# Three reorderings in an encoder layer: a copy at the end of attention, the first gate and up product, and the final norm

**Profile.** How to read it: one execution, slowest core, us unless ns; L and a number is a source line. 1 busy time by engine, 2 the same in 40 slices (tenths; PEclk the granted TensorE clock), 3 DMA queues, 4 the chain that set the end, 5 groups by cost and what they waited for, 6 DMA issues and landing times.

```text
span 696.3 us, 11485 instructions; the slowest of 8 cores (686.3 to 696.3 us)
## 1 busy us (share of the span) xinstructions
PE 668.7 (96%) x4586; PEld 616.3 (89%) x4586; DVE 392.4 (56%) x661; ACT 400.0 (57%) x633; POOL 235.0 (34%) x144
## 2 busy tenths in 40 slices
PE   6999999999999999999979999899999999999994
PEld 6998999999999999999757888787999999999994
DVE  2564663666584737896388888537633333333334
ACT  4685774757675746885567777655533333333332
POOL 1001402253433444200543032045455555554450
PEclk9898999999998999989999999998988998888898
DMA  8852532626262345337301001065465555555511
GB/s 207 252 193 77 149 116 76 185 92 200 78 201 92 126 140 153 104 94 234 115 1 60 1 16 48 0 155 209 151 188 174 181 159 177 168 172 176 182 61 61
DMA packets 29156, 90.88 MB, mean 131 GB/s; under 512 B 6064, under 2 KB 8240, under 8 KB 27824
## 3 DMA queue, kind: packets, MB, share of 16 engines
q1 hardware_dynamic: 28960, 90.16, 41.4%
q10 hardware_dynamic: 144, 0.00, 0.0%
HBM read 84.91 MB, written 5.24 MB: 129 GB/s over the span
## 4 chain that ended last, share of the span: by engine, by line
PE 86%; DVE 8%; ACT 2%; DMA 1%; issue 1%; POOL 1%; SPq 0%; DVEq 0%; ACTq 0%
PE ps_gu L80 6%; PE ps_gu L82 6%; PE ps_gu L81 6%; PE ps_gate L80 5%; PE ps_gate L82 5%; PE ps_gate L81 5%; PE ps_value L80 4%; PE ps_value L82 4%; PE ps_value L81 4%; PE ps_pv L1528 3%; PE ps_y L2243 3%; PE ps_y L2244 3%; PE ps_y L2245 3%; PE ps_t L1515 3%; DVE half_max L1830 2%; PE ps_kv L81 2%
## 5 line engine op out<-in xcount | busy, mean ns | idle before, releaser
L2065 POOL TENSOR_TENSOR gu_lo<-w_chunk,gu_hi 128x1024 fp32r<-128x1024 f32 x44 | 107.1, 2455 | 96.3 <-ACT gu_hi L2076 96.3
L80 PE MATMUL ps_gu<-hT_hi,gu_hi 128*128 128x256 f32 x352 | 103.3, 293 | 0.4 <-POOL gu_lo L2065 0.3
L82 PE MATMUL ps_gu<-hT_hi,gu_lo 128*128 128x256 f32 x352 | 103.1, 293 | 0.0
L81 PE MATMUL ps_gu<-hT_lo,gu_hi 128*128 128x256 f32 x352 | 103.1, 293 | 0.0
L461 POOL TENSOR_TENSOR w_half_lo<-w_raw,w_half_hi 128x1024 fp32r<-128x1024 f32 x20 | 50.1, 2529 | 105.2 <-ACT w_half_hi L527 105.2
L80 PE MATMUL ps_gate<-hT_hi,w_half_hi 128*128 128x256 f32 x288 | 82.4, 286 | 0.0
L82 PE MATMUL ps_gate<-hT_hi,w_half_lo 128*128 128x256 f32 x288 | 82.2, 285 | 0.0
L81 PE MATMUL ps_gate<-hT_lo,w_half_hi 128*128 128x256 f32 x288 | 82.2, 285 | 0.0
L80 PEld LDWEIGHTS ps_gu<-hT_hi,gu_hi 128*128 128x128 f32 x352 | 72.1, 205 | 1.8 <-issue 1.0
L81 PEld LDWEIGHTS ps_gu<-hT_lo,gu_hi 128*128 128x128 f32 x352 | 72.1, 205 | 0.8
L82 PEld LDWEIGHTS ps_gu<-hT_hi,gu_lo 128*128 128x128 f32 x352 | 72.1, 205 | 0.0
(11 more groups left out here) (290 smaller groups left out, 1813.3 us busy)
## 6 DMA issues: line engine op xcount, KB each, us to landing
w_chunk<-in_w_gate_up SPq DMA_DIRECT2D x44, 512.0 KB, 4.7
w_raw<-in_w_halves SPq DMA_DIRECT2D x35, 512.0 KB, 6.8
w_chunk<-in_w_down SPq DMA_DIRECT2D x22, 512.0 KB, 3.9
x_row<-in_x_slots SPq DMA_DIRECT2D x16, 512.0 KB, 4.2
xT<-in_xT_slots SPq DMA_DIRECT2D x7, 1024.0 KB, 7.0
w_out_raw<-in_w_out SPq DMA_DIRECT2D x8, 512.0 KB, 5.0
w_raw<-in_w_i SPq DMA_DIRECT2D x4, 512.0 KB, 6.4
v_split_scratch<-v_stage SPq DMA_DIRECT2D x8, 256.0 KB, 2.3
```

Of the source, the lines that this page charges most:

```text
L80: nc.tensor.matmul(out, s_hi(k), m_hi(k), start=(k == 0), stop=False)
L81: nc.tensor.matmul(out, s_hi(k), m_lo(k), start=False, stop=False)
L82: last = nc.tensor.matmul(out, s_lo(k), m_hi(k), start=False, stop=(k == steps - 1))
L2065: nc.gpsimd.tensor_sub(lo, raw[i % RING][:, :], f32(hi)).then_inc(lo_pool, 1)
```

**Timings so far.**

| what | number |
| --- | --- |
| time | 695.45 us, median of 2 runs (693.8 to 697.1) |
| profiled execution, its own time | 698.21 us |
| its span on the core of the profile (core 1, the slowest of 8) | 696.3 us |
| spans of all cores | 686.3 to 696.3 us |
| busy: TensorE, VectorE, ScalarE, GpSimd | 96%, 56%, 57%, 34% |
| chain that ended last: TensorE, VectorE, ScalarE | 86%, 8%, 2% |
| mean granted clock of TensorE on that core | 0.939 |
| granted clock from 444 to 451 us | 0.76 |
| granted clock from 466 to 482 us | 0.82 |
| granted clock from 482 to 495 us | 1.00 |

**Computes.**

```python
mix = jnp.concatenate([o_hg, o_att], axis=-1)           # o_att = rmsnorm(softmax attention)
x = x + jnp.einsum('ble,ed->bld', mix, w_out[l])
h2 = _rmsnorm(x, norm2_w[l])
gate, up = jnp.split(jnp.einsum('bld,df->blf', h2, w_gate_up[l]), 2, axis=-1)
x = x + jnp.einsum('blf,fd->bld', jax.nn.silu(gate) * up, w_down[l])
...
return _rmsnorm(x, final_norm_w)
```

**Change tried.** At the last unit of attention, ScalarE's first half of the exponentials comes ahead of the last rounding of the unit before, and the copy of a pair's products comes from the next unit to the place behind that first half. The order ends as exponentials (first half), copy, rounding, exponentials (second half); before it was rounding, exponentials, exponentials, and the copy in the next unit.

In the projection, the attention's part of tile 1's second half is cut in two, and the transposes of tile 1's first half go in between. The first gate and up product is taken by steps: its columns 0 to 3 of the contraction for the gate half, the transposes of tile 1's last half, columns 0 to 3 for the up half, then columns 4 to 7 of both. ScalarE rounds one weight chunk ahead of each turned half of tile 1, and VectorE splits tile 1's first half ahead of the last residual add.

In the final norm, GpSimd multiplies the second half row with the weights, ScalarE scales it by the inverse root and starts its store on its own queue; VectorE and SyncE keep the first half row.

```diff
@@ attention, TensorE
-        def project_attention(pe, t, j):
+        def project_attention(pe, t, j, part=None):
+            middle = (EARLY_K + KD) // 2
             pe.wait_ge(mix_lo, t + 1)
-            for k in range(EARLY_K, KD):
+            for k in range(EARLY_K if part != 1 else middle, KD if part != 0 else middle):
...
@@ attention, ScalarE, in the loop over units
-                    if u in (5, 7):
+                    if u in (5, 7) and more:
                         take_products(4 * t + u // 2 - 2, u // 2 - 2, 0 if first else fill(t, 3))
...
                         round_hi(t if u else t - 1, (u - 1) % AH, 1)
                         round_hi(t if u else t - 1, (u - 1) % AH, 2)
-                    final = last and u == AH - 2
-                    if more and not final:
+                    if more:
                         exponentials(U + 1, (u + 1) % AH, 0)
+                    if last and u == AH - 2:
+                        take_products(4 * t + 1, 1, fill(t, 3))
                     if turning:
                         round_hi(t if u else t - 1, (u - 1) % AH, 3)
-                    if final:
-                        exponentials(U + 1, (u + 1) % AH, 0)
                     if more:
                         exponentials(U + 1, (u + 1) % AH, 1)
@@ feed-forward, SyncE: stores of the first half rows alone
-            for n, (t, half) in enumerate(HALVES):
-                sp.wait_ge(out_ready, n + 1)
-                sp.dma_start(out[t * P:(t + 1) * P, half_row(half)], normed[:, t, half_row(half)]).then_inc(stored, 16)
+            for t in range(OT):
+                sp.wait_ge(out_ready, t + 1)
+                sp.dma_start(out[t * P:(t + 1) * P, half_row(0)], normed[:, t, half_row(0)]).then_inc(stored, 16)
@@ feed-forward, GpSimd, behind its last remainder
+            pool.wait_ge(norms_here, 32)
+            for t in range(OT):
+                pool.wait_ge(added, 2 * (OT + t) + 2)
+                nc.gpsimd.tensor_mul(normed[:, t, half_row(1)], x2[:, t, half_row(1)], final_row[:, half_row(1)]).then_inc(weighted, 1)
@@ feed-forward, ScalarE
+            def scale_second_half(t):
+                act.wait_ge(weighted, t + 1)
+                act.wait_ge(x_steps, inverted_at(1, t))
+                nc.scalar.activation(normed[:, t, half_row(1)], normed[:, t, half_row(1)], ACT.Copy,
+                                     scale=x_rstd[:, 1, t:t + 1]).then_inc(second_ready, 1)
+                act.wait_ge(second_ready, t + 1)
+                act.dma_start(out[t * P:(t + 1) * P, half_row(1)], normed[:, t, half_row(1)]).then_inc(stored, 16)
...
-            for i in gate_up_chunks(1):
-                round_chunk(i)
             for half in range(2):
+                round_chunk(gate_up_chunks(1)[half])
                 round_turned(1, half)
...
-            for t in range(OT):
-                squares(1, t)
-                norm_root(1, t)
+            squares(1, 0)
+            square(1, 1, 0)
+            norm_root(1, 0)
+            square(1, 1, 1)
+            scale_second_half(0)
+            norm_root(1, 1)
+            scale_second_half(1)
@@ feed-forward, VectorE
             def scale(t, row):
                 invert(1, t)
-                for half in range(2):
-                    nc.vector.scalar_tensor_tensor(out=normed[:, t, half_row(half)], ...
+                nc.vector.scalar_tensor_tensor(out=normed[:, t, half_row(0)], ...
...
                     for first_half in range(2):
                         split_turned(0, first_half)
-            for half in range(2):
-                split_turned(1, half)
+                    split_turned(1, 0)
+            split_turned(1, 1)
@@ feed-forward, TensorE (turn takes a half of a tile, gate_up(f) keeps f > 0)
+            def first_gate_up():
+                def products(half, part):
+                    cols, bank = slice(half * P, (half + 1) * P), ps_gu[0][:, half * OWN:(half + 1) * OWN]
+                    for k in range(4 * part, 4 * part + 4):
+                        nc.tensor.matmul(bank, gu_hi[0][:, k, cols], hT_hi[:, k, :], start=(k == 0 and half == 0), stop=False)
+                        nc.tensor.matmul(bank, gu_hi[0][:, k, cols], hT_lo[:, k, :], start=False, stop=False)
+                        last = nc.tensor.matmul(bank, gu_lo[0][:, k, cols], hT_hi[:, k, :], start=False, stop=(k == KD - 1 and half == 1))
+                    return last
+                wait_remainders(pe, gate_up_chunks(0)[-1] + 1)
+                pe.wait_ge(lo_ready, 2 * OT - 1)
+                products(0, 0)
+                turn(1, 1)
+                products(1, 0)
+                pe.wait_ge(lo_ready, 2 * OT)
+                products(0, 1)
+                products(1, 1).then_inc(gated, 1)
...
             done["project"](pe, 1, 0)
-            turn(0)
-            done["project"](pe, 1, 1)
-            turn(1)
-            gate_up(0)
+            turn(0, 0)
+            turn(0, 1)
+            done["project"](pe, 1, 1, 0)
+            turn(1, 0)
+            done["project"](pe, 1, 1, 1)
+            first_gate_up()
             spread_rstd()
```

More of the change, by code:

```diff
@@ L1382, in project @@
                                   (lambda k: wo_hi[k][:, cols], lambda k: wo_lo[k][:, cols]), KD, [k])
-        def project_attention(pe, t, j):
+        def project_attention(pe, t, j, part=None):
+            middle = (EARLY_K + KD) // 2
             pe.wait_ge(mix_lo, t + 1)
-            for k in range(EARLY_K, KD):
+            for k in range(EARLY_K if part != 1 else middle, KD if part != 0 else middle):
                 wait_w_out(pe, k)
                 last = project(t, j, k)
-            last.then_inc(projected, 1)
+            if part != 0:
+                last.then_inc(projected, 1)
         done |= {"project": project_attention}
@@ L1979, in feed_forward @@
         gated, silued, activated, act_split = (sem(n) for n in ("gated", "silued", "activated", "act_rounded_and_split"))
-        down_done, out_ready = sem("down_done"), sem("out_ready")
+        down_done, out_ready, weighted, second_ready = (sem(n) for n in ("down_done", "out_ready", "x2_weighted", "second_half_ready"))
         projected = done["projected"]
@@ L2080, in squares, with square @@
                 for half in range(2):
[L2081 to L2084, removed]
+                    square(n, t, half)
+            def square(n, t, half):
+                act.wait_ge(added, 2 * (OT * n + t) + half + 1)
+                wait_for(act, squared, 2 * (OT * n + t) + half - 1)
+                nc.scalar.activation(unread[half][:, :], x2[:, t, half_row(half)], ACT.Square,
+                                     accum_out=x_total[:, n, t, half:half + 1]).then_inc(squared, 1)
+            def scale_second_half(t):
[5 more added lines that the diff above has]
+                act.dma_start(out[t * P:(t + 1) * P, half_row(1)], normed[:, t, half_row(1)]).then_inc(stored, 16)
             def norm_root(n, t):
@@ L2149, in scale @@
                 invert(1, t)
-                for half in range(2):
-                    nc.vector.scalar_tensor_tensor(out=normed[:, t, half_row(half)], in0=x2[:, t, half_row(half)], scalar=x_rstd[:, 1, t:t + 1],
-                                                   in1=row[:, half_row(half)], op0=ALU.mult, op1=ALU.mult).then_inc(out_ready, 1)
+                nc.vector.scalar_tensor_tensor(out=normed[:, t, half_row(0)], in0=x2[:, t, half_row(0)], scalar=x_rstd[:, 1, t:t + 1],
+                                               in1=row[:, half_row(0)], op0=ALU.mult, op1=ALU.mult).then_inc(out_ready, 1)
             def split_turned(t, half):
@@ L2205, in _, with turn @@
         def _(pe):
[L2206 to L2212, removed]
+            def turn(t, half):
+                pe.wait_ge(normed_ready, 2 * t + half + 1)
+                for k in range(4):
+                    last = nc.tensor.transpose(ps_gu[2 * t + half][:, k * P:(k + 1) * P],
+                                               normed[:, t, (4 * half + k) * P:(4 * half + k + 1) * P], const["ident"][:, :])
+                last.then_inc(turned, 1)
             def spread_rstd():
@@ L2226, in gate_up @@
                     cols = slice(half * P, (half + 1) * P)
[L2227 to L2233, removed]
-                last.then_inc(gated, 1)
+                    last = split_products(nc, ps_gu[f % GU][:, half * OWN:(half + 1) * OWN],
+                                          (lambda k: gu_hi[f % 2][:, k, cols], lambda k: gu_lo[f % 2][:, k, cols]),
+                                          (lambda k: hT_hi[:, k, :], lambda k: hT_lo[:, k, :]), KD)
+                last.then_inc(gated, 1)
+            def first_gate_up():
[14 more added lines that the diff above has]
+                products(1, 1).then_inc(gated, 1)
             def down(f):
```

**Estimate beforehand.** TensorE was taken to bound the kernel where the change acts, its chain of waits covering 86% of the span. Gains of 1.8 + 1.4 + 1.0 = 4.2 us took 695.45 to 691.3 us, range 688.3 to 695.3.

**After the run.** The edit saved 0.5% of the run time.

The kernel with the change took 693.25 us (median of 27 runs, 690.12 to 697.93), the kernel before 697.01 us in the same comparisons (26 runs). The ratio is 0.995, with a 95% interval of 0.9933 to 0.9967: 3.5 us faster, between 2.3 and 4.7 us.

The account below looks back on a forecast made before the run.

Parts of the forecast that it names:

- End of attention: Last unit of attention: the products' copy follows ScalarE's first exponential, ending near 443.3, so TensorE multiplies earlier; 1.8 us gained.
- part of a slow stretch: TensorE at attention's end: some time at granted clock 0.76, counted within the 1.8 us gain; no separate size stated.
- First gate and up product: TensorE's 1.47 us wait for the last normalised half: 12 products over finished columns fill it; 1.4 us gained.
- Final norm: Kernel's end: half the scaling on ScalarE and GpSimd, stores on two queues; last store leaves about 1.0 us earlier.
- The other side: Gate, up and down products: fewer gaps lower TensorE's clock; 3% costs 5.7 us, giving 697 us; no separate chance stated.

**Why the prediction was right, but for the final norm.**

The forecast was a gain of 4.2 us in three parts, 1.8, 1.4 and 1.0, and a time of 691.3 us. Measured were 3.5 us (2.3 to 4.7) and 693.25 us. The direction was right, the time lies in the range (688.3 to 695.3 us), and the gain came from gaps in TensorE's chain, as forecast; of the three parts one was right, one too small and one not there. That the sum came out so near is luck, as two errors cancel: the end of attention gave 1.0 us more on most cores than its 1.8, and the final norm nothing of its 1.0.

**The main cause is TensorE's shorter chain at two places, the end of attention and the first gate and up product.** With ScalarE's new order at the end of attention alone the kernel was 2.5 us faster (1.7 to 3.4), with the steps of the first gate and up product alone 1.3 us (0.3 to 2.2), and with the final norm alone not faster (0.1 to 1.9 us slower). On the traces the two stretches of TensorE shrink by 2.8 (on most cores) and 1.35 us with the one part or the other alone, and the gate, up and down products behind them keep their length.

**End of attention: the mechanism was right, its size too small.** The forecast said that the copy of products would end behind the first half of the exponentials instead of behind both, that the transposes would still wait for their remainder, and that 1.5 us of TensorE's wait plus part of a slow stretch, 1.8 us in all, would go. From the last score to the first projection product TensorE needed 12.05 us on most cores and now needs 9.25 on all: 2.8 us. The part that was mis-sized is the clock. Filling the two gaps of the kernel before with 19 idle transposes, and leaving the late copy as it was, gave 10.80 us on all eight cores: the wait is worth 1.55 us and the fallen clock 1.25 us, four times the 0.3 us that the forecast had put on it. (Behind the gaps the granted clock was 0.50 of full speed, 1.2 GHz, on the core of the profile, and 1.00 with the gaps filled.)

**First gate and up product: right.** Foreseen were 1.4 us, from products that fill a wait of 1.47 us for the last normalised half. The wait is gone, and the stretch around it lost 1.35 us with that part alone, 1.2 us on the mean of eight cores with the whole change. By pieces, 1.8 us go behind the projection and 0.4 us come back in it, because four transposes moved from the one to the other.

**Final norm: the step that failed.** The forecast took the last store's issue, 1.0 us earlier, for the end of the kernel, and left out what two transfers at once cost each other. It also read 3.04 us as the time of four issues on one queue, though each issue took 0.34 us and the rest passed between them. Counted from VectorE's first residual add of the final norm, the last issue ended 6.4 us behind it instead of 7.1, a gain of 0.7 us; but the end of the span stayed 10.74 us behind it on the mean of eight cores. Before, the last two stores left 0.7 us apart and landed in 2.0 to 2.3 us each. Now they leave together on two queues and land in 2.5 to 3.0 us. On the profiled core of either kernel the pair's transfers, 256 KB each, pass in the same 1.6 us, at 328 and 329 GB/s, and the first of the pair was issued only 0.1 us earlier than before. With the store of the second tile's first half row left out, the last one landed in 2.0 to 2.3 us, and the span ended 10.07 us behind the add. So the end is held by the transfers of the last pair, and starting the second of them earlier wins nothing. The Trainium skill says the same in "DMA: Bandwidth & Descriptors", section "Issuing engines are not separate DMA queues": transfers started by several engines run on the same engines and interleave, and only the initiating sequencer's time is saved. This trace agrees: 2.5 to 3.0 us for the last two stores where they left together, 2.0 to 2.3 us where they left 0.7 us apart.

GpSimd's product was the other suspect, since VectorE's first scaling took 1.26 us beside it and 0.75 us without it. The Trainium skill names contention between the two engines over SBUF, for VectorE instructions with two inputs there, in "GPSIMD Engine Reference", section "8. Key points", and these two numbers agree. But without that product the end of the span moved by 0.03 us only (10.71 us behind the add): ScalarE's own scaling and store stand ahead of the second tile's root.

**The other side did not come.** The feared way was a lower clock in the gate, up and down products, where TensorE has fewer gaps ahead; it would have cost 5.7 us by the forecast's estimate. From the spreading of the inverse root to the last product the mean of eight cores was 193.6 us before and 193.2 us after, at granted clocks of 0.88 to 0.91 in both. The sum of the two gains at their sizes for most cores is 4.15 us (2.8 and 1.35), within the measured interval; since two of the eight cores had lost no clock before and the slowest core counts, the time need not show all of it.

**What to carry to other kernels.**

A wait of TensorE, where it bounds the kernel, can cost nearly twice its length when the clock falls behind it (here 2.8 us for 1.55 us of wait); look at the durations of the products after the gap, not only at the gap. Where work is moved so that two transfers start at once instead of one behind the other, the earlier start can be paid back in their landing, as it was here: follow the chain to the last byte, not to the last issue. And when a stretch is measured, choose its ends so that what the change moves stays inside.

**What the runs showed of the hardware.**

The same two gaps of TensorE, 0.91 and 1.51 us of idle time with four transposes between them, left the clock at 1.00 on two cores and lowered it on the other six, on one of them to a mean of 0.76 in the 7 us around the gaps and to 0.50 (1.2 GHz) in the products right behind them. The stretch was 10.8, 12.05 or 13.25 us in one and the same execution; with the gaps filled, or one of them closed by the change, all eight cores agree within 0.02 us.

Two stores of 256 KB landed in 2.0 to 2.3 us each when issued 0.66 us apart on one queue, and in 2.4 to 3.0 us when issued 0.03 us apart on two; on one core of each kernel the bytes of both passed at 328 and 329 GB/s.

The two sets of timings differ more than the change: the stretch of gate, up and down products took 193.3 us at a granted clock of 0.90 in the profile before, and 180.3 us at 1.00 in the execution with the final norm alone, with as many products in that stretch. The whole kernel before took 697.01 us in the first set and 676.29 us in the second. In the view by windows of that stretch, the first, and then the second:

```profile
494.20:687.50 193.30, 192.98 (x1278) 180.87 (x1276) 69.89 (x113) 71.93 (x89) 97.15 (x40) 0.90 0.51 160
```

```profile
486.41:666.69 180.28, 179.95 (x1278) 168.19 (x1276) 69.97 (x113) 71.99 (x89) 97.80 (x41) 1.00 0.52 173
```

Whether the chip itself makes this difference, and what sets its clock, was not tried.
